# Compressed keys scored together with the selected keys, the compressed item third in its group, and the wide chunks' evictions shared by two engines

### What is the reference?

```python
s_c = jnp.einsum('bqghd,bcgd->bghqc', qb, kcc) * scale      # kcc: 15 compressed keys per group
p_c = masked_softmax(s_c, cmp_end[None, :] <= t[:, None])
o_c = jnp.einsum('bghqc,bcgd->bqghd', p_c.astype(vcc.dtype), vcc)
...
s_s = jnp.einsum('bqghd,bgqnrd->bghqnr', qb, kg)            # selected keys
p_s = masked_softmax(s_s, m_s)
...
s_w = jnp.einsum('bqghd,bkgd->bghqk', qb, kwb) * scale      # window
...
mixed = (jax.nn.sigmoid(gate_a) * (o_a @ w_o_nsa[l])        # o_a: gated sum of the three, o_b: MLA
         + jax.nn.sigmoid(gate_b) * (o_b @ w_o_mla[l]))
h = h + mixed @ w_out[l]
```

### Which lines change?

Each nsa k prep now copies the group's 15 compressed keys ahead of the selected keys in `kT`, and the first product of each head and token tile of branch 1 covers both. VectorE adds the compressed mask to these scores out of the attention items' `acc` buffers. The cmp item has no scores of its own any more and stands third in its group, behind the two branch-1 items, and its output is added to the sum in `qkv` instead of being written first. Fill units go to every item of the stage but the preps. In the wide pairs ScalarE evicts the first half, once that half's products are done, and VectorE the second. The fill bank's eviction goes ahead of a weight split on ScalarE, and two of the variance and squares calls move by one chunk.

```diff
@@ -201,11 +201,12 @@
         if kind == "nsa":
-            add("cmp", g=g, slot=i % 2, need=need)
             todo = [(pair, br) for br in (1, 2) for pair in (0, 1)]
         for j, (pair, br) in enumerate(todo):
+            if kind == "nsa" and j == 2:
+                add("cmp", g=g, slot=i % 2)
             add("attn", fam=kind, g=g, slot=i % 2, pair=pair, br=br, need=need)
...
@@ -238,6 +239,17 @@
 BLOCKS = {f: ((0, 0), (1, 0), (1, 1)) for f in ("nsa", "mla", "moba", "ret")}
+KC_AT, KS_AT, KW_AT = 1, 16, 16 + SEQ
+def score_cols(it, t):
+    if it["fam"] == "nsa" and it["br"] == 1:
+        return ((16, 16 + P), (32 + P, 32 + 3 * P))[t]
+    bs = [b for b, (tq, _) in enumerate(BLOCKS[it["fam"]]) if tq == t]
+    return bs[0] * P, (bs[-1] + 1) * P
 BLOCKS["xa"] = ((0, 0), (0, 1), (1, 0), (1, 1))
...
@@ -452,17 +465,8 @@
-            plan = {m: 1 for m in range(3)}
-            for m in calls[0]:
-                if items[m]["kind"] == "cmp":
-                    plan.update({m: 1, m + 1: 1, m + 3: 1})
-                elif items[m].get("fam") == "mla" and items[m]["kind"] == "attn":
-                    plan[m] = 1
-            late = [m for m in range(calls[0][-1] - 14, calls[0][-1] + 1) if m not in plan]
-            for m in late:
-                if sum(plan.values()) < FILL_UNITS - 2:
-                    plan[m] = 1
-            plan[calls[0][-1] + 1] = FILL_UNITS - 2 - sum(plan.values())
+            plan = {m: 1 for m in calls[0] if m < 2 or items[m]["kind"] != "prep"}
+            assert sum(plan.values()) == FILL_UNITS - 2
             return plan
...
@@ -724,10 +732,9 @@
                     fresh()
-                    mm = products(w.n["chunk"], 0, COLS, hi, lo, [kt0, kt0 + 1], w.n["group"] % SPLIT,
-                                  half * COLS, 2 * COLS, True, True)
+                    products(w.n["chunk"], 0, COLS, hi, lo, [kt0, kt0 + 1], w.n["group"] % SPLIT,
+                             half * COLS, 2 * COLS, True, True).then_inc(mm_done if half else mm_half, 1)
                     w.n["chunk"] += 1
-                mm.then_inc(mm_done, 1)
                 w.n["group"] += 1
...
@@ -921,16 +928,7 @@
                     elif it["kind"] == "cmp":
-                        if "cmp" in ready:
-                            pe.wait_ge(*ready.pop("cmp"))
-                        pe.wait_ge(prep_done, it["need"])
-                        g = it["g"]
-                        for t in range(TT):
-                            for n in range(HPG):
-                                last = nc.tensor.matmul(
-                                    s[:, (t * HPG + n) * 16:(t * HPG + n) * 16 + NC],
-                                    qT[0:DK, it["slot"], n * SEQ + t * P:n * SEQ + (t + 1) * P],
-                                    kccT[:, g * NC:(g + 1) * NC], start=True, stop=True)
+                        return
                     else:
...
@@ -952,11 +950,15 @@
                                 for t in range(TT):
-                                    at, nk = t * P, (t + 1) * P
-                                    nc.tensor.matmul(o[:, at:at + nk], q[:, t * P:(t + 1) * P], k[:, 0:nk],
+                                    at, end = score_cols(it, t)
+                                    nk = end - at
+                                    if it["br"] == 1:
+                                        at, nk = at - NC, nk + NC
+                                        k = k_[0:d, it["slot"], KC_AT:KS_AT + SEQ]
+                                    nc.tensor.matmul(o[:, at:end], q[:, t * P:(t + 1) * P], k[:, 0:nk],
                                                      start=True, stop=False)
-                                    last = nc.tensor.matmul(o[:, at + nk - P:at + nk], identb[:, :], maskb[:, :],
+                                    last = nc.tensor.matmul(o[:, end - P:end], identb[:, :], maskb[:, :],
                                                             start=False, stop=True)
...
@@ -1321,18 +1322,16 @@
-            def two(dst, r=None, src=lambda s: s):
-                act.wait_ge(mm_done, w.val("used", 1))
-                for half in range(2):
-                    take(lambda t: dst(t, half), r=r, src=src)
-                    w.n["chunk"] += 1
+            def two(n, dst, r=None, src=lambda s: s):
+                act.wait_ge(mm_half, n)
+                take(dst, r=r, src=src)
+                w.n["chunk"] += 2
                 conv(1)
-            two(lambda t, half: kcat[:, t, 8 * half:8 * half + 8, 0:NOPE], R_CKV,
-                lambda s: s.rearrange("p (h d) -> p h d", d=NOPE))
-            two(lambda t, half: vm[:, t, col(half)], R_CKV)
+            two(1, lambda t: kcat[:, t, 0:8, 0:NOPE], R_CKV, lambda s: s.rearrange("p (h d) -> p h d", d=NOPE))
+            two(2, lambda t: vm[:, t, col(0)], R_CKV)
...
@@ -1346,9 +1345,9 @@
                 if m - 1 in FILL_ENDS:
-                    conv(1)
                     if FILL_ENDS[m - 1] == 2:
                         fill_out(0)
+                    conv(1)
...
@@ -1374,8 +1373,15 @@
                         scale = d ** -0.5 if it["what"] == "q" and f != "ret" else 1.0
-                        act.wait_ge(front, m + 1)
-                        nc.scalar.activation((q_ if it["what"] == "q" else k_)[0:d, it["slot"], 0:n],
+                        k0 = 0
+                        if (f, it["what"]) == ("nsa", "k"):
+                            k0 = KS_AT
+                            if it["g"] == 0:
+                                act.wait_ge(cmp_end, 1)
+                            nc.scalar.activation(kT[0:d, it["slot"], KC_AT:KS_AT],
+                                                 kccT[:, it["g"] * NC:(it["g"] + 1) * NC], ACT.Copy)
+                        act.wait_ge(front, fronts(m))
+                        nc.scalar.activation((q_ if it["what"] == "q" else k_)[0:d, it["slot"], k0:k0 + n],
                                              s[0:d, 0:n], ACT.Copy, scale=scale).then_inc(prep_done, 1)
...
@@ -1515,8 +1522,8 @@
             gud(3, last=True)
-            two(lambda t, half: pr[:, t, col(half)])
-            two(lambda t, half: pr[:, t, col(2 + half)])
+            two(3, lambda t: pr[:, t, col(0)])
+            two(4, lambda t: pr[:, t, col(2)])
             for n in range(4):
...
@@ -1721,15 +1728,29 @@
-            block_of(4, {1: cmp_out, 2: lambda: variance(R_CQ, QR)})
-            block_of(4, {1: lambda: turn(chi, clo, 0, 4, gT2[:, 0:4]), 2: lambda: turn(chi, clo, 4, 2, gT2[:, 4:6]),
+            block_of(4, {1: cmp_out})
+            block_of(4, {1: lambda: turn(chi, clo, 0, 4, gT2[:, 0:4]),
+                         2: lambda: (turn(chi, clo, 4, 2, gT2[:, 4:6]), variance(R_CQ, QR)),
                          3: lambda: (variance(R_CKV, KVR), kr_rope())})
                 block_of(1)
-            for _ in range(2):
+            def second_half(dst, r=None, src=lambda s: s):
+                dve.wait_ge(mm_done, w.val("used", 1))
+                c = w.n["chunk"] + 1
+                if r is not None:
+                    dve.wait_ge(rstd_ready, NORMS.index(r) + 1)
+                for t in range(TT):
+                    o, s = dst(t), src(acc[c % 2][:, t * COLS:(t + 1) * COLS])
+                    ins = V.tensor_copy(o, s) if r is None else V.tensor_scalar(o, s, rstd[:, r, t:t + 1], None, ALU.mult)
+                ins.then_inc(acc_free[c % 2], 1)
                 conv(1)
                 w.n["chunk"] += 2
+            second_half(lambda t: kcat[:, t, 8:16, 0:NOPE], R_CKV, lambda s: s.rearrange("p (h d) -> p h d", d=NOPE))
+            second_half(lambda t: vm[:, t, col(1)], R_CKV)
...
@@ -1765,30 +1786,36 @@
                     p, f = it["p"], it["fam"]
-                    dve.wait_ge(front, m + 1)
+                    dve.wait_ge(front, fronts(m))
+                    b4 = const("cadd").rearrange("p (t c) -> p t c", t=TT).unsqueeze(1).to_broadcast([P, 2, TT, NC])
                     for t in range(TT):
-                        bs = [b for b, (tq, _) in enumerate(BLOCKS[f]) if tq == t]
-                        src = v2(s[:, :])[:, :, bs[0] * P:(bs[-1] + 1) * P]
+                        src = v2(s[:, :])[:, :, slice(*score_cols(it, t))]
+                        if t and f == "nsa" and it["br"] == 1:
+                            linked()
+                            mine = slice(2 * it["pair"], 2 * it["pair"] + 2)
+                            link(V.tensor_tensor(
+                                pc_s[:, :, mine, :].rearrange("p t h c -> p h t c"),
+                                v2(s[:, :])[:, :, 0:2 * (16 + P)].rearrange("p h (t c) -> p h t c", t=TT)[:, :, :, KC_AT:KS_AT],
+                                b4, ALU.add))
                         last = V.tensor_reduce(
                 elif it["kind"] == "cmp":
-                    dve.wait_ge(front, m + 1)
-                    sc_ = s[:, 0:TT * HPG * 16].rearrange("p (t h c) -> p t h c", t=TT, h=HPG)[:, :, :, 0:NC]
```

(55 more changed lines are left out.)

### Where does the old version spend its time?

One profiled execution on the slowest core, in us unless ns is written; L12 is line 12 of the kernel. 1 busy time (PEld: TensorE's weight loads), 2 busy tenths in 40 slices (PEclk: granted clock), 3 DMA queues, 4 the chain that ended last, 5 costly groups with the idle time before them and its releaser, 6 DMA issues.

```text
span 2881.0 us, 32420 instructions
## 1 busy us (share of the span) xinstructions
PE 2831.4 (98%) x13401; PEld 2357.9 (82%) x13401; DVE 1475.3 (51%) x1182; ACT 1227.3 (43%) x1263; POOL 14.7 (1%) x28
## 2 busy tenths in 40 slices
PE   9999999999989999999999999989999999999999
PEld 7887888888878888888888888878888888888877
DVE  4444645445545545445445557655554444445555
ACT  5335454345545334333344444444443333333453
POOL 0000000000000000000000000000000000000000
PEclk9999899999999999999999999999999999999999
DMA  7735015556546565555655665524555556556554
GB/s 252 214 125 177 16 45 190 194 187 218 175 132 183 187 196 184 191 185 190 190 190 178 214 193 193 196 73 165 190 188 192 190 190 190 190 191 190 189 175 146
DMA packets 254413, 508.02 MB, mean 176 GB/s; under 512 B 8194, under 2 KB 14928, under 8 KB 253392
## 3 DMA queue, kind: packets, MB, share of 16 engines
q1 hardware_dynamic: 252096, 495.61, 52.9%
q0 software_dynamic: 2016, 10.36, 1.1%
q10 hardware_dynamic: 176, 0.23, 0.0%
HBM read 504.08 MB, written 2.10 MB: 176 GB/s over the span
## 4 chain that ended last, share of the span: by engine, by line
PE 93%; ACT 3%; DVE 2%; issue 1%; DMA 0%; SPq 0%; ACTq 0%; DVEq 0%
PE acc L687 28%; PE acc L689 28%; PE acc L688 28%; PE tb L672 2%; PE tb L1012 2%; PE acc L956 1%; ACT whi L1182 1%; DVE wlo L1553 1%; PE tb L974 1%; PE acc L922 0%; PE tb L806 0%; ACT prob L1391 0%; DMA h<-in_x 0%; DVE negmax L1772 0%; PE acc L930 0%
## 5 line engine op out<-in xcount | busy, mean ns | idle before, releaser
L1553 DVE TENSOR_TENSOR wlo<-raw,whi 128x2048 fp32r<-128x2048 f32 (+1 forms) x470 | 1072.1, 2281 | 1266.3 <-ACT whi L1182 1266.2
L1182 ACT ACTIVATE whi<-raw 128x2048 fp32r<-128x2048 f32 (+1 forms) x470 | 896.7, 1908 | 1466.2 <-PE acc L689 1465.4
L687 PE MATMUL acc<-whi,ahi 128*128 128x512 f32 (+1 forms) x2000 | 779.9, 390 | 8.3 <-issue 3.8
L688 PE MATMUL acc<-wlo,ahi 128*128 128x512 f32 (+1 forms) x2000 | 775.6, 388 | 0.0
L689 PE MATMUL acc<-whi,alo 128*128 128x512 f32 (+1 forms) x2000 | 775.4, 388 | 0.0
L687 PE MATMUL acc<-whi,bhi 128*128 128x512 f32 x1560 | 610.4, 391 | 4.5 <-issue 2.4
L689 PE MATMUL acc<-whi,blo 128*128 128x512 f32 x1560 | 607.9, 390 | 0.0
L688 PE MATMUL acc<-wlo,bhi 128*128 128x512 f32 x1560 | 607.8, 390 | 0.0
L687 PEld LDWEIGHTS acc<-whi,ahi 128*128 128x128 f32 x2000 | 376.3, 188 | 86.2 <-issue 7.3
L689 PEld LDWEIGHTS acc<-whi,alo 128*128 128x128 f32 x2000 | 376.2, 188 | 77.3
L688 PEld LDWEIGHTS acc<-wlo,ahi 128*128 128x128 f32 x2000 | 376.3, 188 | 76.7 <-issue 1.4
(11 more groups left out here) (296 smaller groups left out, 1428.7 us busy)
## 6 DMA issues: line engine op xcount, KB each, us to landing
raw<-in_w_ff SPq DMA_DIRECT2D x128, 1024.0 KB, 5.3
raw<-in_w_in SPq DMA_DIRECT2D x119, 1024.0 KB, 5.1
raw<-in_w_gate SPq DMA_DIRECT2D x44, 1024.0 KB, 5.2
raw<-in_w_up SPq DMA_DIRECT2D x44, 1024.0 KB, 5.1
raw<-in_w_down SPq DMA_DIRECT2D x44, 1024.0 KB, 5.0
raw<-in_w_out SPq DMA_DIRECT2D x16, 1024.0 KB, 5.1
raw<-in_w_o SPq DMA_DIRECT2D x16, 1024.0 KB, 5.0
raw<-in_w_ple_gate SPq DMA_DIRECT2D x16, 1024.0 KB, 5.0
```

The source lines that it names most:

```text
L687: nc.tensor.matmul(o, hi[:, kt, tt], whi[:, slot, wc], start=st, stop=False)
L688: nc.tensor.matmul(o, hi[:, kt, tt], wlo[:, slot, wc], start=False, stop=False)
L1182: nc.scalar.activation(whi[:, g % SPLIT, 0:n_], raw[:, g % RAW, 0:n_], ACT.Copy).then_inc(w_hi, 1)
L1553: V.tensor_tensor(wlo[:, g % SPLIT, 0:n_], raw[:, g % RAW, 0:n_], whi[:, g % SPLIT, 0:n_].bitcast(F32), ALU.subtract).then_inc(w_lo, 1)
```

### How fast was the old version?

| | |
|---|---|
| median of 3 runs | 2877.92 us (2876.64 to 2881.77) |
| profiled execution | 2882.75 us, span 2881.0 us |
| TensorE (PE) busy | 2831.4 us, 98% |
| VectorE (DVE) busy | 1475.3 us, 51% |
| ScalarE (ACT) busy | 1227.3 us, 43% |
| chain that ended last | PE 93%, ACT 3%, DVE 2%, issue 1% |

### Did it help?

Run time stayed within half a per cent, down by 0.19%.

The kernel went from 2878.09 us (median of 20 runs, 2876.16 to 2884.88) to 2873.65 us (2870.09 to 2879.43, 20 runs), 4.4 us less. The ratio is 0.9981, with a 95% interval of 0.9974 to 0.9987. The profiled executions took 2882.75 us before and 2874.71 us after. That of before lies 4.7 us above its median, so the two traces show more of a difference than a typical pair of runs.

The account below looks back on a forecast made before the run. TensorE was taken to bound the kernel in the first attention stage. Score passes -6.4 us, shorter waits -4 and new waits +2 gave -8.4 us: 2869.5 us, range 2861 to 2877.

Parts of the forecast that it names:

- Taking the score passes out saves 6.4 us: First attention stage: removing 64 compressed-score passes of 15 columns frees 7.4 us of TensorE, added columns cost 1.0, net 6.4 less.
- the added columns: First product of each head, 64 passes: 15 more columns cost about 0.016 us each, in all 1.0 us.
- New waits of 2 us for the compressed item: Compressed item in the attention stage: its chain is no longer covered by score products, about 0.5 us per group, 2 in all.
- Shorter waits by 4 us from the evictions: TensorE's waits for kcat (1.4 us), pr (2.4) and the fill bank's eviction (1.3): 4 of 5.1 us go.
- No term for the clock: Attention stage: evenly spread fill might regain or lose clock, left out of the sum; another 80 us at 0.83 costs 13.6 us.

### Why was the prediction right in direction and its sum was not?

The forecast was 2869.5 us, 8.4 us faster, within 2861 to 2877 us. Measured were 2873.65 us, inside the range and 4.4 us faster. The main cause of the measured gain is the split of the wide chunks' evictions between ScalarE and VectorE: with it alone the kernel took 2868.90 us against 2878.35 us. The attention part, by which everything else in the change is meant and to which the forecast gave the larger share, costs time: alone it took 2881.66 us against 2878.37 us. The sum of the two, 9.4 us less and 3.3 us more, is 6.1 us less. The kernel with both is 4.4 us faster, so the parts add up within 2 us. That the forecast had the right sign is in part luck: it rested mostly on the attention part, which went the other way, and a gain from the evictions larger than forecast made up for it.

**Taking the score passes out saves 6.4 us: right as work, wrong as time.** The passes are gone, and the added columns cost even less than the 1.0 us forecast. From its first score pass to the start of its last mask a pair of heads takes 1.74 us where it took 1.65, so the eight pairs cost 0.7 us. (By its two passes of 437 and 307 ns, 15 columns cost 0.015 us and not 0.016, which leaves the 1.0 us as it is.) But with the passes put back into the changed kernel, in the place where the compressed item now stands, it took 2876.52 us, 2.9 us more and not 7.4. TensorE's waits in the stage were then 11.2 us in place of 16.5, so 5.3 of the 7.4 us had filled waits for ScalarE's exponentials.

**New waits of 2 us for the compressed item: this is the step that failed.** TensorE waits 16.5 us in the stage, against 6.9 us in the kernel where only the wide chunks' evictions are shared, so the new waits are 9.6 us and not 2. With the attention part alone the waits are 17.1 us against 6.5 in the kernel before: 10.6 us more waits for 6.4 us less work, and the stage takes 165.3 us in place of 161.7.

The largest part is 5.8 us, 1.45 us per group in place of 0.5, in the step of the compressed item. The forecast looked at how long the item's own chain is and not at what stands ahead of the transposes of the item before it. The timeline of the changed kernel shows the second group (start, duration, engine, line, tiles):

```profile
310.76 0.28 PE L903 MATMUL tb<-whi,alo 128*128 128x256 f32 x1
311.30 0.17 DVE L1878 RECIPROCAL rinv<-sums 128x4 f32<-128x4 f32 x1
311.42 0.37 ACT L1398 ACTIVATE prob<-acc,negmax 128x128 f32<-128x128 f32 x1 [2.47 <-DVE negmax L1800]
...
312.93 0.21 ACT L1398 ACTIVATION_READ_ACCUMULATOR prob<-acc,negmax 128x1 f32 x1
313.24 1.51 PE L976 MATMUL tb<-con,prob 128*128 128x128 f32 x6 [2.20 <-issue]
```

The label "issue" hides the releaser: the transposes start 0.1 us after ScalarE's last exponential record ends (312.93 + 0.21 = 313.14). The compressed item has no scores, and the item two places back is a prep, which has nothing to end. So behind the fill unit TensorE has nothing to do before the transposes of the item before. (In this group VectorE's weight split also stands ahead of the maxima; in the three others the same wait is 0.93, 1.73 and 0.93 us, and in the one with 1.73 six VectorE operations on `qm`, 2.2 us in all, stand ahead of the maxima.) With the compressed item fourth in place of third the kernel took 2868.70 us, 5.0 us less, and the waits fell to 11.6 us. This is the same time as with the shared evictions alone (2868.90 us): even at the better place, of what the passes give back 4.7 us go into waits, and 1.7 us of clock are lost in that trace.

Two more waits had no term in the forecast. The compressed output is now scaled by VectorE in PSUM and then added to `qkv`, two operations of 0.70 and 0.69 us, and the next probability-value products wait 0.85 us for it in each group, 3.4 us in all. With the item fourth this is 0.7 us. And 5.3 us are waits for the exponentials at other items, where the kernel with only the shared evictions has 1.0 us. These stay with the item fourth (5.9 us) and with the passes put back at the third place (5.8 us). Both kernels have nothing of the compressed item at the head of the group, where its score passes stood before; that this is the cause fits, and no run tests it alone.

**Shorter waits by 4 us from the evictions: right mechanism, too small.** The stretches around the two pairs, from the end of the query projection to the first prep and from the transposes of `pin` to those of `h`, are 3.3 and 3.0 us shorter. In the changed kernel the wait of 1.3 us for the fill bank's eviction is gone too, 7.6 us together. The forecast had left out the wait of 1.4 us that stood ahead of the first prep of the stage, behind ScalarE's late eviction of vm. At an equal mean granted clock (0.995) the kernel with only the shared evictions took 2868.19 to 2868.64 us and the kernel before 2876.54 to 2877.29 us, so some 8 us of its 9.4 are not the clock's.

**No term for the clock: a term was missing.** The granted clock in the kernel before falls to 0.50 in three stretches of the stage, 8.5 us short of full speed in that execution. TensorE had no idle time ahead of the longest of them (each row a stretch of the kernel before: its length, busy time of PE, PEld, DVE, ACT and POOL, granted clock, DMA share, GB/s):

```profile
325.00:327.00 2.00, 2.00 (x21) 2.00 (x21) 1.49 (x5) 0.93 (x2) 0.00 (x0) 1.00 0.00 0
327.00:328.00 1.00, 1.00 (x11) 1.00 (x11) 1.00 (x4) 0.47 (x1) 0.00 (x0) 1.00 0.00 0
328.00:331.00 3.00, 3.00 (x17) 3.00 (x17) 2.42 (x9) 0.30 (x1) 0.00 (x0) 0.54 0.00 0
331.00:334.00 3.00, 3.00 (x12) 2.30 (x12) 1.08 (x4) 0.00 (x0) 0.00 (x0) 0.50 0.00 0
```

In the changed kernel 1.8 us are lost. It was not the fill spread (alone: 2879.11 us, 6.8 us lost) and not the score passes (put back: nothing lost). Of ten kernels, each traced in one execution, only those in which the evictions of the first wide pair were shared, and nothing was put ahead of the stage, have 1.8 us or less. With 14 transposes ahead of the stage, 1.5 us more, the kernel with only the shared evictions lost 6.9 us in the stage and took 2879.39 us in place of 2868.90. Its trace is 11.0 us longer, and about 5 of these arise far behind the stage, with a wait of 4.6 us near 1226 us. The two levels are 1.2 and 2.4 GHz. The Trainium skill, "TensorE: Matmul & The Clock Gate", Part 1 (The HAM clock gate), says that the clock gate passes only these two levels, set by a monitor of recent activity that runs freely and does not start anew with the kernel. Stretches at 0.50 and at 1.00 agree with the first; that a shift of 1.5 us moves the falls fits the second, but no run here shows it. What decides whether a given execution loses the clock in the stage stays open. In the typical run of before the loss must be less than the 8.5 us of the profiled one, whose time lies 4.7 us above the median.

### What carries over to other kernels?

- A piece of work on the limiting engine is worth its duration only if something else to do stands ahead of the next wait. Look for what the engine does between issuing a product and using its result, item by item, before moving or removing an item that fills that time.
- A buffer pair that one engine evicts late holds up the limiting engine twice, at the next chunk and at the next stage; sharing the two halves between engines brought 6.3 us from waits alone.
- Where the granted clock in a stage sits between two levels, build each part of a change alone and time it: two parts with opposite signs looked here like one small gain. Then compare executions with the same mean granted clock. The sharing of the last pair's evictions showed nothing in the medians (2878.34 against 2878.37 us) and some 3 us at an equal clock.

### What did the runs show of the hardware?

- The granted clock in a stage of dense short products differs from trace to trace with the same instructions in the stage: it took 154.5 us at 1.00 throughout, 158.4 us with 3.4 us lost and 161.7 us with 8.5 us lost. With 1.5 us of transposes put ahead of it, it took 159.7 us with 6.9 us lost.
- It differs between executions of one kernel too. The kernel with only the first pair's evictions shared took 2869.24 to 2872.81 us in six executions with a mean clock of 0.995 or 0.996, and 2877.01 and 2880.16 us in two with 0.992 and 0.991.
- In the changed kernel TensorE was idle for 16.5 us of a 160.6 us stage in gaps of up to 2.2 us and lost 1.8 us to the clock, while the stage of the kernel before, with 6.5 us of idle time, lost 8.5 us. More idle time did not mean a lower clock.
- An eviction of 128 x 512 from PSUM took 0.60 us on ScalarE and 0.69 us on VectorE:

```profile
L1217 ACT ACTIVATE pr<-acc x4: 593/596/598, 2770.7 to 2776.6; 128x512 f32<-128x512 f32 x4
L1746 DVE COPY pr<-acc x4: 681/687/692, 2773.4 to 2779.4; 128x512 f32<-128x512 f32 x4
```
